# Splitting each up unit of the feed-forward into two halves with down matmuls between them

### Which function is being tuned?

```python
def dwconv3(x, w, b):
    xp = jnp.pad(x, ((0, 0), (1, 1), (0, 0)))
    return xp[:, :-2] * w[0] + xp[:, 1:-1] * w[1] + xp[:, 2:] * w[2] + b

    h = rmsnorm(x, norm2_g) * (1 + sc2) + sh2        # 1024 features
    up = dwconv3(jnp.einsum('btd,df->btf', h, w_up), conv_w, conv_b)
    gate, val = jnp.split(up, 2, axis=-1)            # 2816 each
    y = jnp.einsum('btf,fd->btd', jax.nn.silu(gate) * val, w_down)
    return x + g2 * y
```

### What was edited?

TensorE's loop over the 176 units (and the 13 iterations behind them) is cut into halves. Each iteration does the gate half of the up unit (8 matmuls), then the two down matmuls of the first G tile, then the val half (8 matmuls), then the two down matmuls of the second G tile. Before, both up halves came first, and then all four down matmuls. All matmuls, their operands and banks stay; the semaphores count as before, and the waits stand in front of the first matmul that needs them.

```diff
+                def up_half(i, which):
+                    grp, j = i // NJ, i % NJ
+                    for kc in range(8):
+                        ins = pe.matmul(bank(2 * (i % 3) + which)[:, 0:258],
+                                        lhsT=wup2[j // 2][:, kc, which * 256 + j % 2 * 128:
+                                                          which * 256 + j % 2 * 128 + 128],
+                                        rhs=h2T[:, kc, grp * 256:grp * 256 + 258], start=(kc == 0), stop=(kc == 7))
+                    if which == 1:
+                        ins.then_inc(p_up, 1)
+
+                def down_half(i, which):
+                    grp, tt, qq = down_step(i)
+                    ev = 2 * grp + tt
+                    if tt == 0 and which == 0:
+                        pe.wait_ge(g_G, f0 + NJ * grp + 2 * qq + 2)
+                    j = 2 * qq + which
+                    if ev == 0:
+                        pe.wait_ge(l_wdn[j], 16 * (part + 1))
+                    for h2 in range(2):
+                        if j == 0 and ev > 0:
+                            pe.wait_ge(d_dn, e0 + 2 * ev - 1 + h2)
+                        ins = pe.matmul(bank(6 + h2), lhsT=G[:, (NJ * grp + j) % GSLOTS, tt * 128:(tt + 1) * 128],
+                                        rhs=wdn_u[j][:, h2 * 512:(h2 + 1) * 512], start=(j == 0), stop=(j == NJ - 1))
+                        if j == NJ - 1 and h2 == 0:
+                            ins.then_inc(p_dn, 1)
+                    if which == 1:
+                        ins.then_inc(p_dnq, 1)
+
                 for i in range(FUNITS + DN_LAG):
                     if i < FUNITS:
-                        grp, j = i // NJ, i % NJ
-                        st_ = i % 3
-                        if grp == 0:
-                            pe.wait_ge(l_wup[j // 2], 32 * (part + 1))
+                        if i < NJ:
+                            pe.wait_ge(l_wup[i // 2], 32 * (part + 1))
                         if i >= 3:
                             pe.wait_ge(d_tap, 2 * (f0 + i - 2))
-                        for which in range(2):
-                            for kc in range(8):
-                                ins = pe.matmul(bank(2 * st_ + which)[:, 0:258],
...
-                        ins.then_inc(p_up, 1)
+                        up_half(i, 0)
                     if down_step(i) is not None:
-                        grp, tt, qq = down_step(i)
-                        ev = 2 * grp + tt
-                        if tt == 0:
-                            pe.wait_ge(g_G, f0 + NJ * grp + 2 * qq + 2)
-                        for j in (2 * qq, 2 * qq + 1):
...
-                        ins.then_inc(p_dnq, 1)
+                        down_half(i, 0)
+                    if i < FUNITS:
+                        up_half(i, 1)
+                    if down_step(i) is not None:
+                        down_half(i, 1)
                 stage_barrier(pe, 4 + 3 * part)
```

More of the change, by code:

```diff
@@ L889, in pe_program @@
                 for i in range(FUNITS + DN_LAG):
                     if i < FUNITS:
-                        grp, j = i // NJ, i % NJ
-                        st_ = i % 3
-                        if grp == 0:
-                            pe.wait_ge(l_wup[j // 2], 32 * (part + 1))
+                        if i < NJ:
+                            pe.wait_ge(l_wup[i // 2], 32 * (part + 1))
                         if i >= 3:
                             pe.wait_ge(d_tap, 2 * (f0 + i - 2))
-                        for which in range(2):
-                            for kc in range(8):
-                                ins = pe.matmul(bank(2 * st_ + which)[:, 0:258],
-                                                lhsT=wup2[j // 2][:, kc, which * 256 + j % 2 * 128:
-                                                                  which * 256 + j % 2 * 128 + 128],
-                                                rhs=h2T[:, kc, grp * 256:grp * 256 + 258], start=(kc == 0), stop=(kc == 7))
@@ L903, in pe_program @@
-                        ins.then_inc(p_up, 1)
-                    if down_step(i) is not None:
-                        grp, tt, qq = down_step(i)
-                        ev = 2 * grp + tt
-                        if tt == 0:
-                            pe.wait_ge(g_G, f0 + NJ * grp + 2 * qq + 2)
-                        for j in (2 * qq, 2 * qq + 1):
[L910 to L919, removed]
-                        ins.then_inc(p_dnq, 1)
+                        up_half(i, 0)
```

### What does the profiler show before the change?

How to read it: one execution, slowest core, us unless ns; L and a number is a source line. 1 busy time by engine, 2 the same in 40 slices (tenths; PEclk the granted TensorE clock), 3 DMA queues, 4 the chain that set the end, 5 groups by cost and what they waited for, 6 DMA issues and landing times.

```text
span 1914.7 us, 37799 instructions; the slowest of 8 cores (1889.8 to 1914.7 us)
## 1 busy us (share of the span) xinstructions
PE 1629.5 (85%) x11452; PEld 1053.2 (55%) x11452; DVE 1179.3 (62%) x2548; ACT 976.9 (51%) x2058; POOL 645.6 (34%) x678
## 2 busy tenths in 40 slices
PE   3439988868689999999975898877868999999997
PEld 1115554424467777777742454543436777777775
DVE  0025876735467777777743578774547777777774
ACT  0026777645444454554524578765645455544452
POOL 3253210324343333333335321022535333333333
PEclk9759999869799999999986899995989999999999
DMA  9982332599991011011174223349999101101011
GB/s 133 164 203 74 103 98 91 143 202 259 189 154 46 23 45 45 23 45 39 35 160 142 73 91 120 97 108 216 239 228 166 46 23 46 42 27 45 31 38 45
DMA packets 100189, 196.16 MB, mean 102 GB/s; under 512 B 8838, under 2 KB 54022, under 8 KB 99736
## 3 DMA queue, kind: packets, MB, share of 16 engines
q0 software_dynamic: 64672, 60.04, 23.0%
q1 hardware_dynamic: 35320, 133.71, 21.1%
HBM read 220.18 MB, written 33.57 MB: 133 GB/s over the span
## 4 chain that ended last, share of the span: by engine, by line
PE 59%; DMA 14%; DVE 9%; issue 8%; ACT 6%; POOL 2%; SPq 1%; another core or an unknown queue 1%; DVEq 0%; ACTq 0%; POOLq 0%
PE ps L899 27%; PE ps L915 14%; DMA x<-s_arena 6%; PE ps L689 5%; PE ps L673 4%; DMA s_arena<-w_down 3%; DMA s_arena<-w_ada 2%; DVE s_arena L1341 2%; PE ps L760 2%; ACT s_arena L985 2%; DVE s_arena L1321 2%; PE ps L744 1%; DMA s_arena<-xs 1%; DVE ps L1208 1%; PE ps L632 1%
## 5 line engine op out<-in xcount | busy, mean ns | idle before, releaser
L899 PE MATMUL ps<-s_arena 128*128 128x258 bf16 x5632 | 681.2, 274 | 10.4 <-SPq L617 8.7
L899 PEld LDWEIGHTS ps<-s_arena 128*128 128x128 bf16 x5632 | 548.8, 98 | 158.6 <-issue 16.6
L1441 POOL TENSOR_TENSOR s_arena<-s_arena 128x256 bf16<-128x256 f32 x352 | 257.0, 730 | 604.3 <-ACT s_arena L1101 568.9
L1321 DVE SCALAR_TENSOR_TENSOR s_arena<-ps,s_convw,s_arena 128x256 f32<-128x256 f32 x704 | 337.2, 479 | 194.2 <-ACT s_arena L1089 191.4
L1089 ACT ACTIVATE s_arena<-ps,s_convb,s_convw 128x256 f32<-128x256 f32 x352 | 199.5, 567 | 476.4 <-PE ps L899 475.9
L915 PE MATMUL ps<-s_arena 128*128 128x512 bf16 x1408 | 367.6, 382 | 23.3 <-DMA s_arena<-w_down 10.0
L1324 DVE SCALAR_TENSOR_TENSOR s_arena<-ps,s_convw,s_arena 128x256 f32<-128x256 f32 x704 | 340.5, 484 | 75.6 <-DVE s_arena L1321 2.8
L915 PEld LDWEIGHTS ps<-s_arena 128*128 128x128 bf16 x1408 | 134.2, 98 | 139.6 <-issue 50.7
L1093 ACT ACTIVATE s_arena<-ps,s_convb,s_convw 128x256 f32<-128x256 f32 x352 | 196.9, 559 | 4.6 <-POOL s_arena L1441 4.4
L1376 POOL TENSOR_SCALAR s_arena<-s_arena,s_stat 128x1024 bf16<-128x1024 f32 x37 | 105.1, 2842 | 212.7 <-ACT s_stat L950 212.7
L985 ACT ACTIVATE s_arena<-ps 128x360 bf16<-128x360 f32 (+3 forms) x256 | 132.5, 528 | 83.6 <-DVE ps L1208 42.5
(11 more groups left out here) (91 smaller groups left out, 1593.6 us busy)
## 6 DMA issues: line engine op xcount, KB each, us to landing
s_arena<-rpbT SPq DMA_DIRECT2D x64, 640.0 KB, 4.5
s_arena<-w_up POOLq DMA_DIRECT2D x44, 512.0 KB, 63.3
s_arena<-xs SPq DMA_DIRECT2D x37, 512.0 KB, 4.8
s_arena<-xp SPq DMA_DIRECT2D x32, 512.0 KB, 8.7
x<-s_arena SPq DMA_DIRECT2D x32, 512.0 KB, 10.2
s_arena<-x SPq DMA_DIRECT2D x32, 512.0 KB, 3.3
s_arena<-w_ada POOLq DMA_DIRECT2D x48, 256.0 KB, 11.4
s_arena<-w_down POOLq DMA_DIRECT2D x44, 256.0 KB, 23.9
```

The source lines that it names most:

```text
L899: ins = pe.matmul(bank(2 * st_ + which)[:, 0:258], lhsT=wup2[j // 2][:, kc, which * 256 + j % 2 * 128: which * 256 + j % 2 * 128 + 128], r ...
L1321: dve.scalar_tensor_tensor(out=buf, in0=bank(2 * st_ + w)[:, 0:256], scalar=cw[:, ch, 0:1], in1=buf, op0=ALU.mult, op1=ALU.add).then_inc(d ...
L1441: pool.tensor_tensor(out=G[:, k % GSLOTS, :], in0=cv[st_], in1=sg[st_], op=ALU.mult).then_inc(g_G, 1)
```

### What were the times without the change?

| | |
|---|---|
| time, median of 3 runs (lowest, highest) | 1926.83 us (1915.82, 2104.47) |
| the profiled execution: time, span of its slowest core | 1916.0 us, 1914.7 us |
| spans of the 8 cores | 1889.8 to 1914.7 us |
| TensorE matmuls (PE) | 1629.5 us busy, 85% of the span |
| VectorE (DVE), ScalarE (ACT), GpSimd (POOL) | 62%, 51%, 34% |
| up matmuls (L899) | 681.2 us busy, 5632 of them |
| down matmuls (L915) | 367.6 us busy, 1408 of them |
| chain that ended last, L899 and L915 | 27% and 14% of the span |

### What did the forecast say?

TensorE was taken to bound the kernel, busy 396 of 400 us in the steady feed-forward. Added stalls of 55 us on 1926.8 gave 1982, lowered to 1979 us, range 1958 to 2002; slower by over 2% had chance 0.84.

### Did it help?

Slower: a run takes 3.0% more time than it did.

The kernel became slower: 1972.36 us (median of 4 runs, 1968.78 to 1981.58) against 1921.88 us (median of 4), a ratio of 1.0298 with a 95% interval of 1.0263 to 1.0334. Undisturbed runs alone enter the ratio, which is why it is larger than that of the two medians; on 1921.88 us it is 57 us.

A forecast was written before the change was run, and what follows sets the result against it.

The forecast's parts named there:

- That nothing is saved by the split itself: TensorE's steady feed-forward: matmuls keep number and size, so nothing is saved; extra up/down switches should cost little.
- The wait for G: At a new token group's last G pair, the down matmul is wanted after 1.31 us: stall 1.48, was 0.17.
- The wait for the eviction: Down accumulators' second bank: wanted 1.53 us after the up unit's end, not 2.84; stall 1.87 us, was about 0.57.
- That nothing absorbs the stalls: The added stalls, 55 us in all, remain in the kernel's time, since TensorE is the engine that is late.
- the way to the other side: VectorE starts the eviction earlier, each stall grows only half a microsecond: about 1948 us; within 2% was given 0.13.
- the eviction wait's growth: At accumulators' evictions, fourteen per request group amid up work, each wait costs about 1.3 us more.
- its sum of 55: Seven G waits and fourteen eviction waits per request group, 21 x 1.31 = 27.5 us, twice 55 us.

### Why was the prediction right?

The main cause: at the end of each down accumulation TensorE now reaches its first down matmul about 1.3 us too early for work that has not come closer. In each token group it waits 1.46 us for G where it waited 0.17, and twice 1.87 us for the eviction of banks 6 and 7 where it waited 0.39 and 0.56. That makes 4.08 us by the waits, and the distance of token groups grew by just that (58.83 to 62.91 us). Seven such groups in each of two request groups give 57 us; measured were a ratio of 1.0298, which is 57 us, and 53.5 us between the profiled spans.

- **That nothing is saved by the split itself** held. The step without a wait stayed 2.62 us, and TensorE's busy time 1629 us. With the old order put back only in the last two steps of an accumulation and the first of the next, and the split kept in the other eight of eleven, the kernel was as fast as before (ratio 1.0002, 0.998 to 1.0024); with the split in those three alone it lost everything (1.0314). So neither the doubled changes between 258- and 512-column matmuls nor the later unit end in ordinary steps costs anything that was measured.
- **The wait for G**: the prediction counted the product's end from the preceding unit's up end (2.79 us) and the new deadline from the same point (0.43 + 0.88 = 1.31 us), a stall of 1.48; measured 1.46. The chain hangs on the preceding unit, though the tile's own unit ended one iteration earlier, because ScalarE's program does a unit's SiLU only after its two passes over the next unit (no run changed this order). With the down steps one unit further behind, the wait was gone, the token group 1.46 us shorter, the kernel at a ratio of 1.0205.
- **The wait for the eviction**: predicted 1.87 us, measured 1.87. The eviction begins 1.97 us after the up unit's end because VectorE does two gate taps, which wait for ScalarE's gate pass, ahead of it in its program. Put ahead of these taps it began 0.55 us after the unit's end, the stall fell to 0.46 us, and the kernel stood at a ratio of 1.0114. The Trainium skill, page "PSUM — Partial Sum Buffer", section "Engine vs sequencer instructions", says that VectorE's queue is strictly first in, first out; this agrees, since the same eviction waited or not by its place in the program alone.
- **That nothing absorbs the stalls** held: the way to the other side, in which VectorE catches up in the stall and starts the eviction earlier, did not occur. The chain starts at the up unit's end, which TensorE's own stall delays with it; the eviction began 1.98 us after that end before the change and 1.97 after it.
- **What was slightly off**: the eviction wait's growth was taken as 1.3 us everywhere. It is 1.31 where no wait for G comes just before, and 1.48 in the other half, where it had been only 0.39: the prediction read the wait there as 0.57, which took in the 0.17 us of the wait for G. This adds about 2 us to its sum of 55. The forecast time, 1979 us, still lies 7 us above the measured 1972.36, because it was built on a time before of about 1924 us (1979 - 55), while 1972.36 at a ratio of 1.0298 puts that at 1915.

The Trainium skill, page "TensorE: Matmul & The Clock Gate", section "Back-to-back issue gap", gives a gap of N/2.4 + 2.5 ns for a single warm matmul by itself, by estimate 110 and 216 ns for 258 and 512 columns. The trace has these gaps in its stream: 0.88 us for eight and 0.43 us for two, 110 and 215 ns each. For a sustained stream of weight loads and matmuls the same section of the Trainium skill gives about 131 ns at 512 columns; this does not fit the 215 ns of this trace, and the measurement decides.

### What carries over to other kernels?

When a loop that keeps one engine full is cut finer, count each wait from the event that starts its chain, not from the loop's step: what matters is how much of the engine's own work lies between that event and the wait, and whether it was more than the chain's length. Here 2.6 to 2.8 us of matmuls nearly covered chains of 2.8 and 3.4 us, and the split left 1.3 to 1.5. A split that is free in the ordinary steps can be kept there and left out at the few steps with a deadline, or the deadline can be moved by one more step of lag or by the eviction's place in the other engine's program. Here the first gave back only the wait for G (a ratio of 1.0205 in place of 1.0298) and the second most of the wait for the eviction (1.0114); the two were not run together.

### What did the runs show of the hardware?

Doubling the number of changes between matmuls of 258 and 512 columns, each with its own weights, cost TensorE nothing that was measured: half an iteration took 1.31 us and a whole one 2.62, the same as before, and with the doubled changes in eight of eleven down steps alone the ratio was 1.0002 (0.998 to 1.0024). Stalls of 1.5 and 1.9 us, three to a token group of 63 us, left the granted clock at 1.00 in the stretch from 575 to 975 us.
